# Output projection of a hybrid layer over pairs of token tiles, by seven block products in place of eight

### What is the reference?

```python
D_MODEL, SEQ = 1024, 2048
...
    merged = (gates[:, :, 0] * (y_ssm @ p_ssm.astype(y_ssm.dtype)).astype(jnp.float32)
              + gates[:, :, 1] * (y_attn @ p_attn.astype(y_attn.dtype)).astype(jnp.float32)
              + gates[:, :, 2] * (y_sc @ p_sc.astype(y_sc.dtype)).astype(jnp.float32))
    out = merged.astype(x.dtype) @ w_out.astype(x.dtype)
    return x + rms_norm(out, norm_post)
```

### What does the change do?

The output stage goes over eight pairs of token tiles. A pair is a 2 x 2 block matrix (two tiles by two halves of the channels) and `w_out` another (two halves of the channels by two halves of the columns). Their product is formed from seven block products in place of eight, with four sums on the left side, four on the right and seven sums of results. A block product is 4 x 3 = 12 matmuls of the same shape as before, so a pair takes 84 matmuls where two tiles took 96. The seven right operands are made once, the first three of them (in part) in the merge's last unit, the others in the output stage; the left sums and all low parts of the left operands are made on GpSimd for each pair. The tokens of a pair have one buffer, `m_raw`, and so has each of the seven left operands, and `x` has one buffer for a pair. Stores of the result are issued by SP.

```diff
                         elif k:
+                            sp.wait_ge(o["op"], 1)
+                            sp.dma_start(m_first, merged_tokens(d, 0)).then_inc(o["m_loaded"], 16)
+                            break
+                        else:
                             sp.wait_ge(w_made, UNITS)
-                            for c in range(W_SPLIT, W_AHEAD):
-                                sp.dma_start(ow_raw[c], w["w_out"][0, c * P:(c + 1) * P, :]).then_inc(out_ahead[1 + c], 16)
-                            break
+                            load_block(sp, w, o_raw[1], 1, 1, o["b_loaded"][B22])
                         sp.wait_ge(summed, 2 * u - 5)
                         sp.dma_start(total_of(2 * i + k, 1), total[k]).then_inc(stored[k], 16)
...
-                sp.dma_start(g_t.rearrange("p q t -> p (q t)").rearrange("p (b n) -> p b n", n=P),
-                             d["merged"][:, :, :P].rearrange("b p t -> p b t")).then_inc(out_ahead[0], 16)
                 sp.wait_ge(turned, SECOND - FULL + LATE + 1)
-                for c in range(W_SPLIT):
-                    sp.dma_start(ow_raw[c], w["w_out"][0, c * P:(c + 1) * P, :]).then_inc(out_ahead[1 + c], 16)
+                load_block(sp, w, o_raw[0], 0, 0, o["b_loaded"][B11])
+                load_block(sp, w, o_raw[2], 0, 1, o["b_loaded"][B12])
                 second_half(NM // 2 - 1, True)
...
+                pool.wait_ge(o["m_hi"], 1)
+                tt(m_op[0][1], m_block(m_first, 0, 0), m_op[0][0].bitcast(F32), ALU.subtract).then_inc(o["m"], 1)
...
-                act.wait_ge(out_ahead[0], 16)
                 act.wait_ge(acc_made[0], UNITS - 2)
-                copy(m_hi[:, 0], m_raw[0]).then_inc(parts["m_hi"], 1)
-                for c in range(W_SPLIT):
-                    act.wait_ge(out_ahead[1 + c], 16)
-                    copy(ow_hi[c], ow_raw[c]).then_inc(parts["w_hi"], 1)
+                act.wait_ge(o["b_loaded"][B11], 64)
+                copy(o_hi[0], o_raw[0]).then_inc(o["op_hi"], 1)
+                act.wait_ge(o["t_made"], 2)
+                for k in (1, 2):
+                    copy(o_hi[k], o_raw[k]).then_inc(o["op_hi"], 1)
+                act.wait_ge(o["m_loaded"], 16)
+                copy(m_op[0][0], m_block(m_first, 0, 0)).then_inc(o["m_hi"], 1)
...
-                def lo_of_w(c):
-                    dve.wait_ge(parts["w_hi"], c + 1)
-                    tt(y_lo[c], ow_raw[c], ow_hi[c].bitcast(F32), ALU.subtract).then_inc(parts["w"], 1)
+                def lo_of_operand(k):
+                    dve.wait_ge(o["op_hi"], k + 1)
+                    tt(o_lo[k], o_raw[k], o_hi[k].bitcast(F32), ALU.subtract).then_inc(o["op"], 1)
 
                 with dve.Fori(0, NM // 2 - 1) as i:
                     for k in range(2):
                         second_unit(i, k)
                 second_unit(NM // 2 - 1, 0)
                 u = UNITS - 1
+                b11, b22, b12 = o_raw[:3]
+                for b in (B11, B12):
+                    dve.wait_ge(o["b_loaded"][b], 64)
+                tt(b12, b12, b11, ALU.subtract).then_inc(o["t_made"], 1)
+                dve.wait_ge(o["b_loaded"][B22], 64)
+                dve.wait_ge(o["t_made"], 1)
+                tt(b22, b22, b12, ALU.subtract).then_inc(o["t_made"], 1)
                 gate_lane(0, use_of(0, u))
-                dve.wait_ge(parts["m_hi"], 1)
-                tt(m_lo[:, 0], m_raw[0], m_hi[:, 0].bitcast(F32), ALU.subtract).then_inc(parts["m"], 1)
-                lo_of_w(0)
+                lo_of_operand(0)
                 gate_lane(1, use_of(1, u))
                 add_first(use_of(1, u), 1, UNITS // 2 - 1)
-                for c in range(1, W_SPLIT):
-                    lo_of_w(c)
+                lo_of_operand(1)
...
+def merged_tokens(d, u):
+    return d["merged"][:, :, u * 2 * P:(u + 1) * 2 * P].rearrange("b p t -> p b t")
+def load_block(sp, w, to, rows, cols, loaded):
+    for c in range(4):
+        sp.dma_start(to[:, c * BANK:(c + 1) * BANK],
+                     w["w_out"][0, rows * BANK + c * P:rows * BANK + (c + 1) * P, cols * BANK:(cols + 1) * BANK]
+                     ).then_inc(loaded, 16)
+def m_block(raw, tile, rows):
+    return raw[:, 4 * rows:4 * rows + 4, tile * P:(tile + 1) * P]
+def first_operands(raw, y_lo, spare, att_all):
+    pair = lambda j: y_lo[:, 2 * j:2 * j + 2].rearrange("p a t -> p (a t)")
+    of = [att_all[:, :SEQ], raw[:].rearrange("p a t -> p (a t)"), att_all[:, SEQ:2 * SEQ]]
+    hi, lo = [pair(0), pair(2), spare[:, :SEQ]], [pair(1), pair(3)]
+    m_op = [by_part(spare[:, SEQ + k * DM:SEQ + (k + 1) * DM]) for k in range(2)]
+    return of, hi, lo, of[0].rearrange("p (b t) -> p b t", t=2 * P), m_op
+def by_part(op):
+    return [op[:, part * BANK:(part + 1) * BANK].rearrange("p (c n) -> p c n", n=P) for part in range(2)]
...
+    PAIRS = TILES // 2
     with ExitStack() as stack:
         s = Scope(nc, stack)
-        w_hi, w_raw, m_raw, m_hi, m_lo = output_buffers(raw, work, spare, split, att_all)
-        w_lo = y_lo
-        last_gate = work[:].rearrange("p k t -> p (k t)")[:, 2 * HALF:3 * HALF]
-        x_sb = s.sb("o_x", [P, 2, DM])
-        w_post = s.sb("o_wpost", [P, DM])
-        sq = s.sb("o_sq", [P, 2, DM])
+        hi_rest, lo_rest = s.sb("o_hi", [P, 4, SEQ], F32R), s.sb("o_lo", [P, 5, SEQ], F32R)
+        m_rest = s.sb("o_m", [P, 5, DM], F32R)
+        m_op = m_op + [by_part(m_rest[:, j]) for j in range(5)]
+        x_sb = o_raw[1].rearrange("p (m n) -> p m n", n=DM)
+        o_hi, o_lo = o_hi + [hi_rest[:, j] for j in range(4)], o_lo + [lo_rest[:, j] for j in range(5)]
+        sums = s.sb("o_sums", [P, 4, 4, P])
+        y_even = s.sb("o_y", [P, 2, DM])
         ss, std, rstd = (s.sb(n, [P, 2]) for n in ("o_ss", "o_std", "o_rstd"))
-        y = s.sb("o_y", [P, 2, DM])
-        acc = b_acc[:, :2]
-        w_loaded, post_loaded = out_ahead[1:] + s.sems("o_w_loaded", KC - W_AHEAD), s.sem("o_post_loaded")
-        m_loaded, x_loaded = [out_ahead[0], s.sem("o_m_loaded")], s.sems("o_x_loaded", 2)
-        w_hi_made, w_made, m_hi_made, m_made = (parts[n] for n in ("w_hi", "w", "m_hi", "m"))
-        squared, std_made, rstd_made, last_summed = (s.sem("o_" + n) for n in ("sq_r", "std_r", "rstd_r", "last_summed"))
-        acc_made = s.sem("o_acc_made")
-        acc_taken = s.sem("o_acc_taken")
-        y_made = s.sem("o_y_made")
-        y_free = s.sem("o_y_free")
-        stored = s.sems("o_stored", 2)
+        in_work = work[:].rearrange("p k t -> p (k t)")
+        last_gate = in_work[:, 2 * HALF:3 * HALF]
+        p1, t_sum, u_sum = (in_work[:, j * BANK:(j + 1) * BANK] for j in range(3))
+        y = [y_even[:], work[:, 1].rearrange("p (m n) -> p m n", n=DM)]
+        o_raw = o_raw + [y_even[:].rearrange("p m n -> p (m n)"), work[:, 1], o_raw[2], o_raw[1]]
+        w_post, junk = total_odd, s.ps("o_junk", [P, DM])[:]
+        acc = b_acc[:].rearrange("p l t -> p (l t)")
+        X, W, R0, R1 = (acc[:, j * BANK:(j + 1) * BANK] for j in range(4))
+        bank_of = [X, R0, R1, W, X, R0, W]
+        weight_of = [(0, 0), 1, 0, 2, (0, 1), 3, (1, 1)]
...
+        def weight(u, k):
+            which = weight_of[k]
+            return sums[:, which] if isinstance(which, int) else m_block(m_raw, *which)
+        def wait_totals(eng, slots):
+            for k in slots:
+                eng.wait_ge(total_stored[k], 16 * (20 // 2) + 16)
         with nc.Block() as block:
             @block.sync
             def _(sp):
...
+                def load_m(u):
+                    sp.wait_ge(m_made, PRODUCTS * u)
+                    sp.dma_start(m_raw, merged_tokens(d, u)).then_inc(m_loaded, 16)
+                def load_x(u):
+                    if u:
+                        sp.wait_ge(y_made, 2 * u)
+                    else:
+                        sp.wait_ge(op_ready, 7)
+                    sp.dma_start(x_sb, w["x"][0, 2 * u * P:2 * (u + 1) * P, :].rearrange("(m p) n -> p m n", p=P)
+                                 ).then_inc(x_loaded, 16)
+                def store(u):
+                    for m in range(2):
+                        sp.wait_ge(y_made, 2 * u + m + 1)
+                        sp.dma_start(out[0, (2 * u + m) * P:(2 * u + m + 1) * P, :], y[u % 2][:, m]).then_inc(y_stored[u % 2], 16)
+                load_block(sp, w, o_raw[3], 0, 0, again_loaded[0])
+                sp.wait_ge(last_summed, 2)
+                load_block(sp, w, o_raw[4], 1, 0, again_loaded[1])
+                sp.wait_ge(op_ready, 3)
+                load_block(sp, w, o_raw[5], 1, 1, again_loaded[2])
                 sp.dma_start(d["merged"][KC - 1, :, HALF:], total_odd[:]).then_inc(total_stored[1], 16)
+                load_m(1)
+                wait_totals(sp, range(2))
                 sp.dma_start(w_post[:], w["norm_post"][0:1, :].to_broadcast([P, DM])).then_inc(post_loaded, 16)
+                load_x(0)
+                for u in range(PAIRS):
+                    if u + 2 < PAIRS:
+                        load_m(u + 2)
```

(242 more changed lines are left out.)

36 lines of the change are left out of this document (removed).

### Where does the old version spend its time?

How to read it: one execution, slowest core, us unless ns; L and a number is a source line. 1 busy time by engine, 2 the same in 40 slices (tenths; PEclk the granted TensorE clock), 3 DMA queues, 4 the chain that set the end, 5 groups by cost and what they waited for, 6 DMA issues and landing times. The chain is left out here.

```text
span 2764.9 us, 45652 instructions
## 1 busy us (share of the span) xinstructions
PE 2683.8 (97%) x17046; PEld 2202.4 (80%) x17046; DVE 1526.3 (55%) x2475; ACT 1175.3 (43%) x2207; POOL 1486.3 (54%) x1055
## 2 busy tenths in 40 slices
PE   6999999999999999999999999999999989999998
PEld 5888888888887788888888777777788877788787
DVE  6335322599452528864333565665788885843432
ACT  6232232233223443322222556556678754532332
POOL 6777767777786777777775455454000253232000
PEclk9999999999999999999999999999999999999999
DMA  3557333333224332322244556465777578954543
GB/s 126 144 176 216 132 107 122 102 111 107 63 76 159 131 124 98 114 86 62 84 114 130 197 176 192 156 193 165 209 218 200 154 232 259 316 164 152 190 138 112
DMA packets 469469, 415.30 MB, mean 150 GB/s; under 512 B 43328, under 2 KB 414272, under 8 KB 464192
## 3 DMA queue, kind: packets, MB, share of 16 engines
q1 hardware_dynamic: 467008, 404.81, 47.5%
q0 software_dynamic: 2304, 8.39, 0.9%
HBM read 282.60 MB, written 130.55 MB: 149 GB/s over the span
## 5 line engine op out<-in xcount | busy, mean ns | idle before, releaser
L559 PE MATMUL p_acc<-h_kept,w_hi 128*128 128x512 f32 x1216 | 476.8, 392 | 10.8 <-DVE h_kept L780 3.8
L560 PE MATMUL p_acc<-h_kept,w_hi 128*128 128x512 f32 x1216 | 474.8, 390 | 0.0
L561 PE MATMUL p_acc<-h_kept,w_lo 128*128 128x512 f32 x1216 | 474.7, 390 | 0.0
L440 POOL TENSOR_TENSOR w_lo<-p_sums,w_hi 128x512 fp32r<-128x512 f32 x300 | 387.0, 1304 | 147.8 <-ACT w_hi L655 147.8
L655 ACT ACTIVATE w_hi<-p_sums 128x512 fp32r<-128x512 f32 x300 | 189.6, 633 | 508.7 <-PE p_acc L561 475.3
L280 DVE TENSOR_TENSOR p_stage<-p_acc,work 128x512 f32<-128x512 f32 x172 | 138.4, 807 | 277.5 <-PE p_acc L561 277.4
L559 PEld LDWEIGHTS p_acc<-h_kept,w_hi 128*128 128x128 f32 x1216 | 229.2, 188 | 61.0 <-DVE h_kept L780 4.2
L561 PEld LDWEIGHTS p_acc<-h_kept,w_lo 128*128 128x128 f32 x1216 | 229.3, 189 | 48.0
L560 PEld LDWEIGHTS p_acc<-h_kept,w_hi 128*128 128x128 f32 x1216 | 229.2, 189 | 46.9
L559 PE MATMUL p_acc<-p_ops,w_hi 128*128 128x512 f32 x608 | 237.0, 390 | 0.0
L560 PE MATMUL p_acc<-p_ops,w_hi 128*128 128x512 f32 x608 | 236.5, 389 | 0.0
(11 more groups left out here) (335 smaller groups left out, 6062.5 us busy)
## 6 DMA issues: line engine op xcount, KB each, us to landing
raw<-w_in SPq DMA_DIRECT2D x100, 512.0 KB, 4.8
work<-s_gates SPq DMA_DIRECT2D x48, 512.0 KB, 7.3
p_rawb<-w_in SPq DMA_DIRECT2D x38, 512.0 KB, 3.7
keep<-w_in SPq DMA_DIRECT2D x38, 512.0 KB, 4.9
s_xbc<-p_stage SPq DMA_DIRECT2D x32, 512.0 KB, 2.6
work<-s_xbc SPq DMA_DIRECT2D x16, 1024.0 KB, 6.3
att_all<-s_att SPq DMA_DIRECT2D x24, 528.0 KB, 5.3
s_gates<-p_stage SPq DMA_DIRECT2D x24, 512.0 KB, 6.4
```

The source lines that it names most:

```text
L440: tt(w_lo[:, k], weight(u, k), w_hi[:, k], ALU.subtract).then_inc(w_made, 1)
L559: pe.matmul(bank, hi, ops[k][:, 0, c], start=c == 0, stop=False)
L560: pe.matmul(bank, hi, ops[k][:, 1, c], start=False, stop=False)
L561: last = pe.matmul(bank, lo, ops[k][:, 0, c], start=False, stop=c == 3)
```

### How long did it take before?

| | us |
|---|---|
| time, median of 3 | 2764.07 (2759.74 to 2764.17) |
| profiled execution, its own time | 2766.55 |
| its span | 2764.9 |
| PE busy | 2683.8 (97%) |
| DVE busy | 1526.3 (55%) |
| ACT busy | 1175.3 (43%) |
| POOL busy | 1486.3 (54%) |
| first matmul of the output stage | 2578.87 |

### What was expected?

Each pair was taken as bound by a round through token load, GpSimd, ScalarE and VectorE. Six pairs +14, first pair +8, start +3, last pair -3, tail +1: +23, shaded to +20, giving 2784 us, range 2764 to 2802.

### What happened to the run time?

Change in run time: +1.6%.

| | before | after |
|---|---|---|
| time, median of 5 runs each, us | 2762.47 (2759.74 to 2764.17) | 2809.71 (2799.02 to 2810.07) |
| span of the profiled execution | 2764.9 | 2808.4 |
| from the start of the merge's last matmul to the first product of the output stage | 1.3 | 4.0 |
| first to last matmul start of the output stage | 176.0 | 221.5 |
| from there to the end | 10.1 | 9.5 |

The changed kernel is slower: ratio 1.0158, 95% interval 1.0144 to 1.0173, which is 47 us. The last three lines of the table account for 2.7 + 45.5 - 0.6 = 47.6 us, so the whole loss lies in and just ahead of the output stage. The spans themselves differ by only 43.5 us, since the merge's last matmul started at 2573.4 in the profiled execution after and at 2577.6 in the one before.

What follows compares the result with a forecast made beforehand.

Steps and rivals of the forecast that it cites:

- a round through the engines: Output stage, each pair: token load, ScalarE, VectorE's finishing and sums, then product seven, put at 22 to 25 us.
- The saving: Output stage: 96 of 768 matmuls removed, 21.6 us, all on the path.
- 24 us for a pair: Six pairs: VectorE's sums end at 22, product seven adds 2.7; 24 likely against 21.6 for two tiles, +14.
- The finishing: VectorE in each pair: four finishing operations at about 2.3 us each, ahead of the sums that free product seven's bank.
- Contention as a reason: VectorE's finishing: two SBUF operands while GpSimd runs make an operation 2.14 us, against 1.22 with a PSUM source.
- The first pair: First pair of the output stage: seven VectorE operations of 2.4 us and copies between pace products, about 30 us, +8.
- the gap on TensorE ahead of the stage: Start of output stage: token load and split delay the first products to near 2582 from 2578.9, +3.
- the last pair: End of the output stage: the last pair runs at 19 us, -3.
- the tail: After the last products: a PSUM sum ahead of squares and finish, 1.28 us for its first operation, +1.
- The shading: Whole kernel: the sum of +23 was lowered to +20, as some waits were said to overlap.

### Why the direction was right and the size was not

The prediction was slower, 2784 us, at most 2802; measured were 2809.7 us, ratio 1.0158. The direction and the round that sets a pair's time held, but the loss, 47 us, was over twice the 20 that were forecast.

- **The main cause** of the slower kernel, as forecast, is a round through the engines that is longer than TensorE's work for a pair: product seven, copy and low part of the seventh left operand, then the loads of tokens and `x`, then the finishing of the pair before on VectorE, then the two sums that free product seven's bank. In the changed kernel it took 26.75 us. With a second token buffer and the finishing put behind the sums, each pair from the third on took 19.04 us at full clock and the kernel 2770.9 us, ratio 1.0012: about 40 of the 47 us came back. Each edit alone left pairs of 23 to 24 us on average.
- **The saving** of 96 matmuls was 21.8 us (at 0.227 each) and is real: with both edits a pair takes 19.0 us, where two tiles took 22.0 before. It does not show in the total even there: the output stage was only 1.9 us shorter than before, as its first two pairs took 38.9 and 21.2 us, and 6.5 us more went by just ahead of it and behind it.
- **The step that failed most: 24 us for a pair.** The forecast had product seven of a pair, the last of its block products, start 22 us into the pair, gave it 2.7 us, and took 24. The six pairs from the second on took 165.4 us, 27.6 each, 33.3 us over before where 14 were forecast. In the third to the seventh pair product seven did start 21.6 to 21.9 us into the pair, so the chain up to it was priced rightly. The term that was mis-sized is product seven itself, 5.3 us and not 2.7, for the clock was left out: behind each wait of 5.3 us TensorE ran 10 to 14 matmuls 0.427 us apart in place of 0.227, which cost 2.6 us a pair on average, nearly all of it inside the round. The rest is that 22 + 2.7 had been taken as 24, and that the second pair took 30.4 us, its product seven starting only after 25.6.
- **The finishing came out near its forecast partly by luck.** Four wide operations of 2.3 us each were forecast, 9.2 in all; in one such pair three took 2.1 to 2.3 us and one 1.5, 8.1 in all, and 1.2 us went by in a wait for `x` that the forecast did not have, since SP issues that load behind the tokens' load and the stores.
- **Contention as a reason** for the length of these operations held. They read two operands from SBUF while GpSimd runs; with one operand of each finishing operation in PSUM these took 1.29 and 1.22 us, and the kernel 2789.5 us, 0.75% less. The Trainium skill, page "SBUF — State Buffer", section "SBUF: two separate sides", has VectorE's operations with two SBUF inputs and GpSimd's operations take turns under an exclusive lock, each held for a whole instruction; the trace agrees, with 1.22 against 2.1 to 2.3 us on VectorE and 1.3 against 2.3 on GpSimd. But it is not the limit by itself, since with both edits the two still met and TensorE was full.
- **The first pair** was forecast at 30 us, 8 more than two tiles before, from VectorE's chain of right operands alone; together with the wait behind it, it took 36.8, 14.8 more. Its last matmul started after 33.4 us, and the second pair began another 3.4 us later, for want of its tokens. The failed step is that GpSimd and the second pair's load were not looked at there. GpSimd's four sums, two of them slowed from 1.3 to 3.3 us beside VectorE's operations over 2048 elements, held product two back, which started 8.8 us after the matmul before it, and the clock fell for 9 matmuls. But this meeting does not set the pair by itself. In the kernel with a second token buffer and the finishing behind the sums, VectorE was made to wait until GpSimd's sums were done: product two then waited 3.2 us in place of 6.6, products four and five waited longer, and nothing came back (2769.7 against 2770.9 us). With VectorE's five low parts left out of that kernel 7 us came back. So both chains set the start; how the 14.8 us divide between them stays open.
- **The smaller terms**: the gap on TensorE ahead of the stage rose by 2.7 us (forecast 3), the last pair took 2.5 us less (forecast 3), the tail 0.6 us less (forecast 1 more). In the tail the finishing ended 6.4 us after the last matmul's start where it was 4.6, so 1.8 later, but the last store ended 3.1 us after that in place of 5.4; it is now issued by SP and not by GpSimd, and whether that is the reason is not shown.
- **The shading** of the sum from +23 to +20 went the wrong way. Waits in one round do not overlap; they add, and they bring the half clock with them.

### What carries over to other kernels?

Before counting saved matmuls, follow one unit round all engines and queues, from the operation that frees a buffer back to itself, and add up loads, waits and operations that merely stand in front in an engine's order: no engine was full here, and 27 us went by for 19 us of matmuls. A wait of some microseconds on TensorE costs more than itself, here half as much again. An order in which work for the pair before stands ahead of the sums that free an accumulator, and a queue in which stores and loads stand behind a load that waits for the last operand, are each enough to lose what the fewer products win: with only the first left in, the kernel's ratio to the one before was 1.0075, with only the second 1.0102.

### What was not expected of the hardware?

- The clock fell behind shorter waits too. With a second token buffer TensorE had seven waits of 2.5 to 3.0 us (from matmul start to matmul start). Behind five of them matmuls came 0.427 us apart, 8 of them each time, beginning 0.3 to 1.3 us after the matmuls had begun again; behind two the clock did not fall at all.
- A GpSimd operation of 512 elements beside VectorE operations of 2048 elements took 3.31 us, 1.29 alone, so 2.0 more. VectorE's operations of that width took 3.3 to 3.4 us there and 2.28 with GpSimd idle, 1.1 more: wide operations on VectorE hurt short ones on GpSimd more than the other way round.
- With one PSUM operand, VectorE's finishing and GpSimd's sums went on side by side at 1.29, 1.22 and 1.30 us, each as if alone.
